# Rotary turns in two hybrid layers: TensorE products replaced by a row exchange through DMA and four-tile VectorE operations

## The edit

Per group of four tiles (diff queries, diff keys, moba queries, moba keys) ScalarE's queue now issues DMAs that copy the partner rows of all four tiles into a scratch area (SWAPPED, four tiles of TM): four copies of 8 rows for a diff group, two copies of 16 rows for a moba group, 4 KB in each row. VectorE multiplies the scratch by the sine table, the tiles by the cosine table, both tables broadcast over the four tiles, and adds them: three operations of 128x1024. The sign has moved into the sine table, whose rows outside the turned ones are zero. The matrices diff_rot and moba_rot leave the table that is loaded at the start (256 of 3,073 columns). Copies are issued at steps 44, 53, 60 and 68, and the turns start at 47, 56, 63 and 71. TensorE's rotation products of the hybrid layers are gone; the MLA rotation stays as it was.

```diff
--- before.py
+++ after.py
@@ -33,7 +33,7 @@
        ("fox_fb", 2), ("diff_norm", 2), ("gla_norm", 2), ("gla_ba", 4), ("diff_lam", 8), ("gla_wa2", 512)]
 
 TAB = [("ident", 128), ("ones", 256), ("chunk", 256), ("causal", 256), ("diff_cos", 256), ("diff_sin", 256),
-       ("moba_cos", 256), ("moba_sin", 256), ("diff_rot", 128), ("moba_rot", 128), ("mla_rot", 128),
+       ("moba_cos", 256), ("moba_sin", 256), ("mla_rot", 128),
        ("freq", 1), ("pool_inv", 64), ("gla_mask", 192), ("head_row", 512)]
 
 
@@ -299,9 +299,12 @@
 
 
         MLA_ROPE = [(k, "mla_rot", big(CD_COS), big(CD_SIN)) for k in (CD_KR, CD_QR, CD_QR + 1, CD_QR + 2, CD_QR + 3)]
-        ROPE_DIFF, ROPE_MOBA = [[(at + h, f"{kind}_rot", tcol(f"{kind}_cos", T), tcol(f"{kind}_sin", T))
-                                 for at in tiles for h in range(4)]
-                                for kind, tiles in (("diff", (Z_DQ, Z_DK)), ("moba", (Z_MQ, Z_MK)))]
+        TURNS = (("diff", Z_DQ), ("diff", Z_DK), ("moba", Z_MQ), ("moba", Z_MK))
+        TURN_ROWS = {"diff": [(0, 8, 8), (8, 0, 8), (64, 72, 8), (72, 64, 8)], "moba": [(0, 16, 16), (16, 0, 16)]}
+        SWAPPED = TM[:, 8:12, :]
+
+        def across(table):
+            return tcol(table, T).rearrange("p (a t) -> p a t", a=1).broadcast_to([P, 4, T])
 
         GROUPS = ("gla", "fox", "diff", "moba")
         GROUP_OUT = {"gla": Z_GQ, "fox": Z_FQ, "diff": Z_DQ, "moba": Z_MQ}
@@ -848,7 +851,6 @@
                 o0 = c["output"]
                 c["side"] = together(
                     later(10, gla_levels(l, o0)), later(40, log_gates(l)),
-                    later(48, rope(ROPE_DIFF)), later(59, rope(ROPE_MOBA)),
                     later(62, heads("fox", l, o0 + 13, o0 + 33)), later(74, gla_heads(l, o0 + 29)),
                     later(78, heads("diff", l, o0 + 21, o0 + 41)), later(102, heads("moba", l, o0 + 29, o0 + 45)),
                     later(103, head_norm(M[:, 4:8, :], (BANK[5], BANK[5]))))
@@ -1244,6 +1246,15 @@
             def attend():
                 c["side"] = later(10, heads("dsa", 0, c["unit"] + RUN_V.units))
 
+            def swap(l, n, o0):
+                kind, at = TURNS[n]
+                act.wait_ge(sem("bank_free"), o0 + at + 4)
+                if n or l:
+                    act.wait_ge(sem("roped"), len(MLA_ROPE) + 16 * l + 4 * n)
+                for src, dst, rows in TURN_ROWS[kind]:
+                    act.dma_start(SWAPPED[dst:dst + rows], BIG[src:src + rows, at:at + 4, :]).then_inc(sem("swapped"), 16)
+                yield
+
             def gate(group, l, g0):
                 n = step_no(c, "gate")
                 act.wait_ge(sem("bank_free"), g0 + 4 * (GROUPS.index(group) + 1))
@@ -1259,6 +1270,7 @@
                 c["gates"] = o0 + 45
                 c["side"] = together(
                     later(10, gla_levels(l, o0)), later(37, log_gates(l)),
+                    *(later(at, swap(l, n, o0)) for n, at in enumerate((44, 53, 60, 68))),
                     later(62, heads("fox", l)), later(76, gla_heads(l)), later(78, heads("diff", l)),
                     later(102, heads("moba", l)), later(102, diff_norm(l)),
                     *(later(at, gate(group, l, o0 + 45)) for group, at in GATE_AT.items()))
@@ -1689,6 +1701,18 @@
                     TT(big(k), big(k), TM[:, 10 + n % 2, :], ALU.add).then_inc(sem("roped"), 1)
                     yield
                 dve.wait_ge(sem("roped"), c["rope"])
+
+            def turn(l, n):
+                kind, at = TURNS[n]
+                x = BIG[:, at:at + 4, :]
+                dve.wait_ge(sem("swapped"), 16 * step_no(c, "swapped", len(TURN_ROWS[kind])))
+                TT(SWAPPED, SWAPPED, across(f"{kind}_sin"), ALU.mult).then_inc(sem("turn"), 1)
+                yield
+                TT(x, x, across(f"{kind}_cos"), ALU.mult).then_inc(sem("turn"), 1)
+                yield
+                dve.wait_ge(sem("turn"), step_no(c, "turn", 2))
+                TT(x, x, SWAPPED, ALU.add).then_inc(sem("roped"), 4)
+                yield
 
             def rope_mla():
                 v.memset(BIG[64:128, CD_KRZ, :], 0.0)
@@ -1917,7 +1941,7 @@
             def hybrid(l):
                 c["side"] = together(
                     later(10, gla_levels(l)), later(36, log_gates(l)),
-                    later(48, rope(ROPE_DIFF)), later(59, rope(ROPE_MOBA)),
+                    *(later(at, turn(l, n)) for n, at in enumerate((47, 56, 63, 71))),
                     later(62, heads("fox", l)), later(75, gla_heads(l)), later(78, heads("diff", l)),
                     later(102, heads("moba", l)), later(103, diff_norm(l)),
                     *(later(at, gate(group, l)) for group, at in GATE_AT.items()))
@@ -2081,7 +2105,7 @@
     for at in range(0, P, dim):
         for half in (0, 1):
             rows = slice(at + half * rot // 2, at + (half + 1) * rot // 2)
-            cos[rows], sin[rows] = np.cos(ang).T, np.sin(ang).T
+            cos[rows], sin[rows] = np.cos(ang).T, (1 if half else -1) * np.sin(ang).T
     return cos, sin
 
 
@@ -2095,7 +2119,7 @@
     t["causal"] = np.concatenate([off, np.where(k <= q, 0, NEG)], 1)
     t["diff_cos"], t["diff_sin"] = rope_tables(64, 16, 500000.0)
     t["moba_cos"], t["moba_sin"] = rope_tables(128, 32, 500000.0)
-    t["diff_rot"], t["moba_rot"], t["mla_rot"] = turn(8, 64), turn(16, 128), turn(32, 64)
+    t["mla_rot"] = turn(32, 64)
     t["freq"] = (10000.0 ** (-(np.arange(P) % 32) / 32.0))[:, None]
     inv = np.stack([1.0 / np.minimum(np.arange(16) + 1, wn) for wn in (2, 4, 8, 16)])
     t["pool_inv"] = np.broadcast_to(inv.reshape(1, 64), (P, 64))
```

## The program it belongs to

```python
def rope_table(seq, rot_dim):
    inv_freq = ROPE_THETA_2 ** (-jnp.arange(0, rot_dim, 2, dtype=jnp.float32) / rot_dim)
    ang = jnp.arange(seq, dtype=jnp.float32)[:, None] * inv_freq[None, :]
    return jnp.cos(ang), jnp.sin(ang)

def partial_rope(t, cos, sin):
    half = cos.shape[-1]
    rot = 2 * half
    t1, t2, rest = t[..., :half], t[..., half:rot], t[..., rot:]
    c = cos.astype(t.dtype)
    s = sin.astype(t.dtype)
    return jnp.concatenate([t1 * c - t2 * s, t1 * s + t2 * c, rest], axis=-1)

def hybrid_layer(...):
    h = rms_norm_2(x, norm_g)
    p = split_columns(jnp.einsum("bsd,de->bse", h, w_in))
...
    q1, q2 = diff_pair(p["diff_q"])
    k1, k2 = diff_pair(p["diff_k"])
    q1, q2, k1, k2 = (partial_rope(t, *rope_diff) for t in (q1, q2, k1, k2))
...
    mq = partial_rope(to_heads(p["moba_q"], HEAD_DIM), *rope_moba)
    mk = partial_rope(to_heads(p["moba_k"], HEAD_DIM), *rope_moba)
...
    return x + jnp.einsum("bse,ed->bsd", mixed, w_out)
```

## Where the time went without the edit

| what | before |
|---|---|
| time, median of 3 runs | 2883.1 us (2882.58 to 2884.81) |
| time of the profiled execution | 2885.24 us |
| its span | 2883.4 us, 54264 instructions |
| TensorE busy (PE) | 2792.3 us, 97% |
| VectorE busy (DVE) | 1899.2 us, 66% |
| ScalarE busy (ACT) | 1378.7 us, 48% |
| chain that ended last, by engine | PE 89%; DVE 5%; ACT 3%; POOL 2%; issue 1%; DMA 1% |
| DMA, mean | 167 GB/s, 16 engines 50% busy with the main queue |

### Its profile

One profiled execution on the slowest core, in us unless ns is written; L12 is line 12 of the kernel. 1 busy time (PEld: TensorE's weight loads), 2 busy tenths in 40 slices (PEclk: granted clock), 3 DMA queues, 4 the chain that ended last, 5 costly groups with the idle time before them and its releaser, 6 DMA issues.

```text
span 2883.4 us, 54264 instructions
## 1 busy us (share of the span) xinstructions
PE 2792.3 (97%) x20454; PEld 2616.2 (91%) x20454; DVE 1899.2 (66%) x2829; ACT 1378.7 (48%) x1931; POOL 375.1 (13%) x344
## 2 busy tenths in 40 slices
PE   8999999999999999989999999999999999999998
PEld 8998889999988899889999988899878889987887
DVE  4585567666655687668666655586667766676775
ACT  4434555444543457445444443453345454334553
POOL 0060022222211000021222211000000010000001
PEclk9999999999999999999999999999999999999999
DMA  6455445555555454344555555444444455444454
GB/s 227 162 168 183 139 139 176 187 178 186 179 189 187 141 176 154 132 147 147 187 178 186 179 188 188 154 161 162 159 146 156 161 188 164 163 158 149 151 168 139
DMA packets 131916, 481.75 MB, mean 167 GB/s; under 512 B 14768, under 2 KB 14896, under 8 KB 131632
## 3 DMA queue, kind: packets, MB, share of 16 engines
q1 hardware_dynamic: 130608, 475.06, 50.0%
q10 hardware_dynamic: 1152, 4.47, 0.4%
HBM read 477.38 MB, written 2.10 MB: 166 GB/s over the span
## 4 chain that ended last, share of the span: by engine, by line
PE 89%; DVE 5%; ACT 3%; POOL 2%; issue 1%; DMA 1%; ACTq 0%; DVEq 0%; POOLq 0%
PE BANK L450 52%; PE BANK L455 16%; PE BANK L456 8%; PE BANK L471 7%; DVE WLO L1293 2%; ACT WHI L879 1%; PE BANK L522 1%; PE BANK L827 1%; PE BANK L817 1%; PE BANK L462 1%; DMA TB<-tab 1%; PE BANK L676 1%; DVE TM L1885 0%; POOL M L2000 0%; DVE TM L1315 0%
## 5 line engine op out<-in xcount | busy, mean ns | idle before, releaser
L450 PE MATMUL BANK<-H,WHI 128*128 128x256 f32 x8256 | 1518.5, 286 | 33.1 <-DVE H L1303 29.6
L1293 DVE TENSOR_TENSOR WLO<-RING,WHI 128x1024 fp32r<-128x1024 f32 x902 | 1115.4, 1239 | 629.7 <-ACT WHI L879 623.1
L879 ACT ACTIVATE WHI<-RING 128x1024 fp32r<-128x1024 f32 x902 | 950.4, 1055 | 937.6 <-PE BANK L450 415.7
L450 PEld LDWEIGHTS BANK<-H,WHI 128*128 128x128 f32 x8256 | 1300.8, 193 | 43.3 <-issue 35.4
L450 PE MATMUL BANK<-H,WLO 128*128 128x256 f32 x4128 | 1173.3, 284 | 0.0
L450 PEld LDWEIGHTS BANK<-H,WLO 128*128 128x128 f32 x4128 | 797.7, 193 | 0.0
L455 PE MATMUL BANK<-BIGR,WHI 128*128 128x512 f32 x1536 | 543.0, 399 | 3.6 <-DVE BIGR L1913 3.6
L456 PE MATMUL BANK<-BIGR,WLO 128*128 128x256 f32 x1536 | 431.4, 281 | 0.0
L455 PEld LDWEIGHTS BANK<-BIGR,WHI 128*128 128x128 f32 x1536 | 288.6, 188 | 75.8 <-DVE BIGR L1913 4.2
L456 PEld LDWEIGHTS BANK<-BIGR,WLO 128*128 128x128 f32 x1536 | 290.2, 189 | 0.0
L471 PE MATMUL BANK<-WHI,H 128*128 128x512 f32 x640 | 213.7, 403 | 1.7 <-DVE BIG L1391 1.7
(11 more groups left out here) (279 smaller groups left out, 2272.3 us busy)
## 6 DMA issues: line engine op xcount, KB each, us to landing
RING<-w SPq DMA_DIRECT2D x902, 512.0 KB, 3.3
X<-xT ACTq DMA_DIRECT2D x4, 512.0 KB, 10.0
TB<-tab ACTq DMA_DIRECT2D x1, 1536.5 KB, 16.5
outT<-M SPq DMA_DIRECT2D x3, 512.0 KB, 2.9
V<-vec ACTq DMA_DIRECT2D x1, 644.0 KB, 18.7
outT<-M SPq DMA_DIRECT2D x2, 256.0 KB, 3.2
BIG<-pos ACTq DMA_DIRECT2D x1, 128.0 KB, 3.5
V<-vec ACTq DMA_DIRECT2D x1, 8.0 KB, 6.8
```

Source lines behind the costliest of these rows:

```text
L450: last = mm(bank[:, 0:T], wt[s][:, kk, :], x, start=start and n == 0, stop=stop and n == 2)
L879: A(WHI[at % SPLIT][:, :, :], RING[at % RAW][:, :].rearrange("p (k n) -> p k n", k=UB), ACT.Copy)\
L1293: TT(WLO[at % SPLIT][:, :, :], RING[at % RAW][:, :].rearrange("p (k n) -> p k n", k=UB), WHI[at % SPLIT][:, :, :].bitcast(f32), ALU.subtra ...
```

## Timing with the edit

The kernel needs nearly the same time, 0.39% less.

The kernel after takes 2872.36 us (median of 6 runs, 2871.13 to 2875.73) against 2884.64 us for the kernel before beside it: ratio 0.9961, 95% interval 0.995 to 0.9972, so 12.3 us less by the medians and 8.1 to 14.4 us by the interval. The profiled execution took 2871.55 us, with a span of 2869.8 us.

The account below looks back on a forecast made before the run. The prediction took TensorE to bound the kernel where the change acts. Its terms, 13.8 + 1.0 + 0.7 - 1.5 = 14.0 us less, gave 2869 us, range 2865.5 to 2875.

Parts of the forecast that it names:

- The term for the products: Hybrid layers' projections: removing 16 rotation products in each of two layers saves 32 x 0.43 = 13.8 us, all on the chain.
- The waits that go with the products: TensorE's waits for VectorE before rotation products (1.6 us in the first layer) go; 1 us counted for both layers.
- What the longer VectorE operations cost: Among the fox heads: longer four-tile VectorE operations cause waits, 1.5 us given back.
- The term for the table: Start of the kernel: table load of 16.47 us on the chain, 1/12 smaller, at most 1.4 us, 0.7 counted.
- The way to the other side: Exchanges land late behind weight loads, VectorE holds up weight splits; eight 3 us stalls give 2893 us; chance of slower 0.03.

## Looking back

### Why the prediction was right, and which of its terms were off

The prediction said 2869 us, in a range of 2865.5 to 2875, because TensorE is the engine that sets the end and the change takes products out of its queue. The kernel took 2872.4 us, 12.3 us less than before (interval 8.1 to 14.4 us) instead of 14.0 us. The mechanism was right; all four terms of the sum were off in size, in part against each other.

**The main cause is TensorE's own time for the 32 rotation products: they cost 12.1 us.** With 32 products of the same size put back into its queue, results unused and nothing waiting for them, and all the rest of the change kept, the kernel took 2884.7 us against 2882.7 us for the kernel before, a ratio of 1.0003 (0.9994 to 1.0013). By their ratios to the kernel before that is 12.1 us more than the kernel after takes, and the whole gain is gone, although the exchange by DMA and the four-tile operations on VectorE are still there. This was the step of the prediction that carried it: in the chain of waits each product stood with 0.43 us between units that followed one another without a gap, and the traces show 0.42 us gained at each of the first eight (of sixteen) in either layer. By the Trainium skill, "FP8 and Floating Point Precision", section "TensorE Precision Notes", a true FP32 product takes four passes through the array. The trace agrees with it as far as it goes: one product of 256 columns shows as two matmuls and adds 0.43 us, while a product of the split operands with the same 256 columns adds 2.87 / 24 = 0.12 us, so 3.6 times as much.

**The term for the products was too large: 13.8 us were counted, 12.1 us came.** The prediction gave each of the 32 its full time. For the first eight of a layer that was right, 3.4 us. The second eight lie partly among the fox heads, where TensorE also waits ahead of the heads' products, in part for VectorE's copy of a head's output, and brought 2.7 us in the first layer. Over nearly the same stretch of that layer TensorE was idle for 1.2 us without the rotations and for 0.5 us with them, each time ahead of the heads' products: 0.7 us of the time that was freed became waiting.

**The waits that go with the products were worth more than counted: 1.7 us for 1.0 us.** Before, each product after the first of a group was held until VectorE had read the bank, and three of these holds in the first layer left TensorE idle, for 1.6 us in all. With the products back but waiting for nothing, the kernel was 0.9 and 0.8 us faster than the kernel before over the second eight of the two layers. That kernel also has VectorE's lighter four-tile operations, so a part of the 1.7 us may be theirs; no run separates them.

**What the longer VectorE operations cost was taken too low: 1.5 us were given back in the sum, 3.3 us in the kernel.** The prediction looked at VectorE's total work, which did shrink (three operations of 1.22 us for four tiles, against twelve that sum to 5.0 us), and at its busy share. What counts is what stands behind a long operation. In each layer one sine product of 1.22 us stood ahead of the eviction that ends the projection, for 0.5 us, and one ahead of the copy of a head's output, for 1.1 us. The prediction looked for such waits among the fox heads only, where they came to 2.3 us; the 1.0 us at the end of the two projections it did not have. With the turns behind the heads' operations in each step, and the turn of the diff keys one step later so that it clears the eviction, both losses vanished: 7.1 and 6.9 us gained in the two layers for 5.4 and 5.2 us, and the kernel took 2867.9 us, 0.9947 of the kernel before (0.9931 to 0.9964). Among the heads the rule of the Trainium skill, "Perfetto Trace Analysis", section "Tensor Engine Instruction (MATMUL, LD_WEIGHTS)", that VectorE works strictly first in, first out, is what the trace shows: the copy ran behind the turn where the turn came first in the program, and ahead of it where the order was exchanged.

**The term for the table was wrong: 0.7 us were counted, nothing was found.** The prediction took a load that is 1/12 smaller to end sooner. With the two unused matrices put back the load ended at 19.83 us, as in the kernel after. After the first weight units the trace after led by 1.9 us. 1.5 us of that comes from a stretch of 3.4 us at half clock (1.2 GHz), which the trace before has from 21.4 us on and the trace after has not; such a stretch was there again near 20 us in three more traces of changed kernels, two of them with the small table. The other 0.4 us is the load's end (20.23 us before), and it does not follow the table's size. The change has no part in it that these runs show.

**The way to the other side did not open.** The prediction feared that the exchanged rows land late and VectorE stands. The rows were issued 10.8 to 14.2 us before their use in the first hybrid layer, more than the 8.6 us counted, and VectorE stood no longer than 0.04 us ahead of any of the eight turns. The price of the exchange is on ScalarE's queue, 0.63 us in the median for each of 24 issues, and nothing is listed as waiting for that.

Together: 12.1 + 1.7 - 3.3 = 10.5 us in the two layers. The three terms come from the same traces as that total, so their adding up is no proof of its own. Term by term the prediction was off by -1.7, +0.7, -1.8 and -0.7 us, 3.5 us in all; that the medians come closer to it, with 12.3 us, is not its merit. The 1.8 us between 12.3 and 10.5 us lie inside the interval and have no cause in the change that these runs show; between the two profiled executions one stretch at half clock at the start alone makes 1.5 us.

### What to carry to other kernels

Where one engine's queue runs without gaps, an operation taken out of it is worth what it adds to the chain, not its recorded duration, and only as long as the engine does not come to wait for somebody else; count the two kinds of stretches apart. Merging small operations of a helper engine saves work, but each merged one blocks that queue for its whole length: put it behind the short operations that the leading engine waits for, which here was worth 3.5 us of TensorE's time in the two layers, for a change in the order of a list and one start moved by a step. The transfer of a few rows between partitions cost nothing on the chain here, with its issue 10.8 to 14.2 us ahead of its use.

### What the runs showed of the hardware

A DMA issue holds ScalarE's queue for 0.63 to 0.71 us where it moves 8 rows of 4 KB (1.26 us for the first one) and for 0.51 to 0.61 us where it moves 16; the first group of four took 3.2 us of the queue. The prediction had counted nothing for it.

The granted clock falls to half for short stretches at places that lie within 3 us of the same time in all six traces (near 406, 973, 1075, 1171 and 1860 us), but some come and go: near 20 us five of six traces have one, and the trace with the products back has one of 3.4 us at 2785 us that no other has. The one at the start costs 1.5 us: the first 24 products took 4.36 us in the trace before against 2.87 us in the trace after. The Trainium skill, "TensorE: Matmul & The Clock Gate", section "What's actually happening", says that how many matmuls run at the low clock is variable from run to run for one and the same kernel. The six runs of the kernel after bear out that the low clock's share varies, and the time with it: the three with a mean granted clock of 0.990 took 2871.1 to 2872.0 us, the three with 0.989 took 2872.8 to 2875.7 us. So a term of 1 to 2 us between two traces may be nothing but the clock. Where the low clock falls is another matter: the one kernel of which there are two traces (before) had it at the same places both times.

In the wide form of TensorE's products (512 and 256 columns in turn) a unit takes 2.83 us in four of the traces and 2.77 us in two over the 30 units of the first hybrid layer's output projection, at clock 1.00 and without a gap; in the second layer's output projection it is 2.83 us in four and 2.77 us in two again, but not the same two. What sets this pace was not found.
